# Modulation rows one unit at a time beside the front phase's blocks, and attention's first head loaded and split in pieces

**Trace summary.** One profiled execution on the slowest core, in us unless ns is written; L12 is line 12 of the kernel. 1 busy time (PEld: TensorE's weight loads), 2 busy tenths in 40 slices (PEclk: granted clock), 3 DMA queues, 4 the chain that ended last, 5 costly groups with the idle time before them and its releaser, 6 DMA issues. The chain is left out here.

```text
span 3316.1 us, 44186 instructions
## 1 busy us (share of the span) xinstructions
PE 2958.2 (89%) x16957; PEld 2358.5 (71%) x16957; DVE 2016.9 (61%) x2532; ACT 1032.9 (31%) x1412; POOL 1041.0 (31%) x670
## 2 busy tenths in 40 slices
PE   6999999997969999999999979979934999999991
PEld 3888888885757666766676657868823888888880
DVE  4428374655457777778777745554565455666653
ACT  4311111111433333333333332223412343333433
POOL 0000000000113334333333445412104766666651
PEclk8999999998979999999999999989956999999995
DMA  5212131313430110110110136565403566666656
GB/s 209 102 40 109 67 126 50 111 56 144 139 88 6 25 30 12 26 30 12 26 25 6 56 114 207 168 216 172 145 24 129 183 195 204 201 197 197 206 158 249
DMA packets 137123, 369.87 MB, mean 112 GB/s; under 512 B 19670, under 2 KB 46268, under 8 KB 126556
## 3 DMA queue, kind: packets, MB, share of 16 engines
q1 hardware_dynamic: 97788, 266.28, 24.2%
q0 software_dynamic: 23616, 73.51, 8.2%
q10 hardware_dynamic: 15552, 27.79, 2.3%
HBM read 264.60 MB, written 102.89 MB: 111 GB/s over the span
## 5 line engine op out<-in xcount | busy, mean ns | idle before, releaser
L1262 DVE TENSOR_REDUCE at_mpart<-at_mx 128x2 f32<-128x512 f32 x574 | 369.1, 683 | 167.9 <-PE at_mx L1196 166.6
L1109 ACT ACTIVATE at_w<-at_sc 128x1024 f32<-128x1024 f32 (+1 forms) x296 | 299.0, 1012 | 541.0 <-PE at_sc L1172 511.7
L1150 POOL TENSOR_TENSOR at_part<-at_part,at_w 128x512 f32<-128x512 f32 x224 | 300.7, 1342 | 401.9 <-ACT at_w L1109 398.4
L2240 POOL TENSOR_TENSOR moe_gu_lo<-moe_raw_gu,moe_gu_hi 128x2048 fp32r<-128x2048 f32 x64 | 298.5, 4669 | 108.3 <-ACT moe_gu_hi L2279 107.8
L512 DVE SCALAR_TENSOR_TENSOR fr_r<-fr_r,fr_dw 128x2334 f32<-128x2334 f32 x120 | 318.0, 2650 | 3.9
L373 PE MATMUL fr_po<-hT_hi,fr_w_hi 128*128 128x512 f32 (+1 forms) x800 | 297.5, 372 | 2.2 <-PE fr_tp L373 1.2
L1208 PE MATMUL at_acc<-at_w,V 128*64 128x256 f32 (+1 forms) x2368 | 296.1, 387 | 0.0
L373 PE MATMUL fr_po<-hT_hi,fr_w_lo 128*128 128x512 f32 (+1 forms) x800 | 294.9, 369 | 0.0
L373 PE MATMUL fr_po<-hT_lo,fr_w_hi 128*128 128x512 f32 (+1 forms) x800 | 294.7, 368 | 0.0
L1290 DVE TENSOR_TENSOR at_part<-at_part,at_w 128x512 f32<-128x512 f32 x224 | 261.0, 1165 | 19.7 <-ACT at_w L1109 7.7
L2360 DVE TENSOR_TENSOR moe_d_lo<-moe_raw_d,moe_d_hi 128x1024 fp32r<-128x1024 f32 x64 | 186.6, 2915 | 104.4 <-ACT moe_d_hi L2300 99.7
(11 more groups left out here) (356 smaller groups left out, 6846.0 us busy)
## 6 DMA issues: line engine op xcount, KB each, us to landing
moe_raw_gu<-w_gate_up SPq DMA_DIRECT2D x64, 1024.0 KB
moe_raw_d<-w_down SPq DMA_DIRECT2D x64, 512.0 KB, 3.5
fr_wm<-w_ada_rows POOLq DMA_DIRECT2D x32, 512.0 KB, 4.5
gates_scratch<-fr_r ACTq DMA_DIRECT2D x64, 256.0 KB, 2.0
mx_gates<-gates_scratch SPq DMA_DIRECT2D x64, 256.0 KB, 3.2
fr_raw<-w_in SPq DMA_DIRECT2D x28, 512.0 KB, 4.5
fr_r<-x POOLq DMA_DIRECT2D x18, 512.0 KB, 4.6
raw<-mixed_scratch SPq DMA_DIRECT2D x9, 1024.0 KB, 6.7
```

Of the source, the lines that this page charges most:

```text
L1109: act.activation(w[:, g % NW, :, 0:n], sc[:, 2 * (g % 2):2 * (g % 2) + 2, 0:n], ACT.Exp, scale=SM_SCALE).then_inc(exp_done, 1)
L1150: pool.tensor_tensor(part[:, j % 2, 1, 0:n], before, w[:, g % NW, 1, 0:n], ALU.add).then_inc(add_p, 1)
L1262: dve.tensor_reduce(mpart[:, 2 * half:2 * half + 2, c], max_bank(m, half), AX.X, ALU.max).then_inc(red_done[half], 1)
L2240: pool.tensor_tensor(gu_lo[:, slot], raw_gu[:, slot], gu_hi[:, slot].bitcast(F32), ALU.subtract).then_inc(glo_done, 1)
```

**Timings so far.**

- median of 3 runs: 3317.36 us (3314.8 to 3324.37)
- the profiled execution: 3317.82 us, span 3316.1 us
- TensorE busy: 2958.2 us (89%)
- VectorE busy: 2016.9 us (61%)
- ScalarE, GpSimd busy: 1032.9, 1041.0 us (31%, 31%)
- last row units of the front phase on TensorE: 797.72 us
- first load of the latents phase issued: 811.51 us
- first load of attention issued: 934.30 us
- one gate tile, from the row loads of two tiles in a row: 746.90 to 772.97 us

**Task.**

```python
# per request group: x (n x 1024), n = 2048 (sample) and 256 (prompt)
m = silu(mod_vec) @ w_ada + b_ada                      # 6 x 1024 "modulation rows"
sh1, sc1, g1, sh2, sc2, g2 = split(m, 6)
h = rmsnorm(x, norm1) * (1 + sc1) + sh1
conv_in, q_a, kv_a, k_rope, gate_lin = split(h @ w_in) # w_in: 1024 x 3488
a, b = split(conv_in); v = a * sigmoid(b)              # 512 channels
v = depthwise_conv(v, 31 taps) + dw_b                  # then layernorm, silu, @ w_conv_out
q = rmsnorm(q_a) @ w_qb; ckv = rmsnorm(kv_a)           # latents
attn = softmax(q @ k.T * scale) @ value                # 8 heads, 64 + 32 rotary
x = x + g1 * ((sigmoid(g_conv) * conv_out + sigmoid(g_attn) * attn_out) @ w_out)
x = x + g2 * expert_choice_moe(rmsnorm(x, norm2) * (1 + sc2) + sh2)
```

**Modification.** The 32 row units are spread over 32 places of `ROW_AT`, one in each b tile and two in each gate tile, after a block; the last is in the second gate tile of the last group. VectorE adds rows 0 to 15 and 16 to 31 in the tile that holds unit 15 and unit 31, ahead of that tile's taps. In attention the first head is loaded in eight pieces with a semaphore each, GpSimd instead of VectorE splits their low parts and that of the rotary keys of the second buffer, and TensorE waits for only as many pieces as a step of the first block needs.

```diff
@@ -122,6 +122,7 @@
     OUT = FRONT_OUT + [(j, b) for j in range(2, J) if KINDS[j] in "mg" for b in range(NBL)]
     AT = {jb: n for n, jb in enumerate(OUT)}
     GATES = [j for j in range(J) if KINDS[j] == "g"]
+    ROW_AT = [(j, b) for j in range(J) for b in {"b": (2,), "g": (1, 4)}.get(KINDS[j], ())][:32]
     PO = 3
     with ExitStack() as ctx:
         p = Scope(nc, ctx, "fr")
@@ -433,13 +434,14 @@
                             if b == NBL - 1:
                                 pe.wait_ge(b_done, q + 1)
                                 pe.sem_inc(tile_done, 1)
+                            if (j + 1, b) in ROW_AT:
+                                row_unit(ROW_AT.index((j + 1, b)))
                     elif KINDS[j] in "mg":
                         pe.wait_ge(lo_done, j + 1)
                         for b in range(NBL):
                             single(j, b)
-                        if KINDS[j] == "g":
-                            for n in range(2):
-                                row_unit(2 * GATES.index(j) + n)
+                            if (j, b) in ROW_AT:
+                                row_unit(ROW_AT.index((j, b)))
 
             @block.vector
             def _(dve):
@@ -551,10 +553,12 @@
                             split_lo(j + 1)
                         if KINDS[j] == "g":
                             g = GATES.index(j)
+                            if j == ROW_AT[15][0]:
+                                add_rows(0)
+                            elif j == ROW_AT[31][0]:
+                                add_rows(1)
                             for w in range(8 * (g % 4), min(8 * (g % 4) + 8, TAPS)):
                                 tap(g // 4, w)
-                            if g % 8 == 7:
-                                add_rows(g // 8)
 
 
 def latents_phase(nc, t, V, ident, raw, room, other, wc_hi, wc_lo):
@@ -976,12 +981,13 @@
         mx = p.ps("mx", [P, 2, BLK])
         acc = p.ps("acc", [P, 2, BLK])
         k_ld, q_ld, kpe_ld, o_st = p.sem("k_ld"), p.sem("q_ld"), p.sem("kpe_ld"), p.sems("o_st", 2)
-        hi_piece, lo_piece, kpe_hi, kpe_lo = (p.sem(n) for n in ("hi_piece", "lo_piece", "kpe_hi", "kpe_lo"))
+        hi_piece, lo_piece, lo_first, kpe_hi, kpe_lo = (p.sem(n) for n in ("hi_piece", "lo_piece", "lo_first", "kpe_hi", "kpe_lo"))
         s_mm, exp_done, pv_mm, sum_mm = (p.sem(n) for n in ("s_mm", "exp_done", "pv_mm", "sum_mm"))
         add_d, add_p = p.sem("add_d"), p.sem("add_p")
         m_mm, red_done = p.sems("m_mm", 2), p.sems("red_done", 2)
         mfin_done, tr_done, row_done = (p.sem(n) for n in ("mfin_done", "tr_done", "row_done"))
         o_done, const_done = p.sem("o_done"), p.sem("const_done")
+        first_ld = p.sems("first_ld", PIECES)
         sums_ld, inv_done, inv_st, div_done = (p.sem(n) for n in ("sums_ld", "inv_done", "inv_st", "div_done"))
         w_ld, w_hi_done, w_lo_done = p.sem("w_ld"), p.sem("w_hi_done"), p.sem("w_lo_done")
         SPLITS = [(h, 30) for h in range(1, 5)] + [(H - 1, 6 + 6 * k) for k in range(CT)]
@@ -1000,6 +1006,12 @@
             c = slice((r - 4) * QC, (r - 3) * QC)
             return raw_q[:, c], q_hi[u][0:HQ, c], q_lo[u][:, c]
 
+        def pieces(b, c):
+
+            if b:
+                return PIECES
+            return max(2, FIRST.index(((key_tiles(b, c) + 2) * P - 1) // KC) + 1)
+
         def key_tiles(b, c):
             return 2 * c if b < NB else (PAST + S) // P
 
@@ -1015,12 +1027,23 @@
         with nc.Block() as block:
             @block.sync
             def _(sp):
+                def load_first():
+
+                    for r in FIRST:
+                        if r < 4:
+                            c = slice(r * KC, (r + 1) * KC)
+                            sp.dma_start(raw_k[0:NOPE, c], t["k"][0:NOPE, c]).then_inc(first_ld[r], 16)
+                        else:
+                            c = slice((r - 4) * QC, (r - 3) * QC)
+                            sp.dma_start(raw_q[0:NOPE, c], t["qn"][0:NOPE, c]).then_inc(first_ld[r], 16)
+                            sp.dma_start(raw_q[NOPE:HQ, c], t["qr"][0:ROPE, c]).then_inc(first_ld[r], 16)
+
                 def load(h):
-                    if h:
-                        sp.wait_ge(lo_piece, PIECES * (h - 1) + 4)
+                    if h > 1:
+                        sp.wait_ge(lo_piece, PIECES * (h - 2) + 4)
                     sp.dma_start(raw_k[0:NOPE, :], t["k"][h * NOPE:(h + 1) * NOPE, :]).then_inc(k_ld, 16)
-                    if h:
-                        sp.wait_ge(lo_piece, PIECES * h)
+                    if h > 1:
+                        sp.wait_ge(lo_piece, PIECES * (h - 1))
                     sp.dma_start(raw_q[0:NOPE, :], t["qn"][h * NOPE:(h + 1) * NOPE, :]).then_inc(q_ld, 16)
                     sp.dma_start(raw_q[NOPE:HQ, :], t["qr"][h * ROPE:(h + 1) * ROPE, :]).then_inc(q_ld, 16)
 
@@ -1052,17 +1075,18 @@
 
                 def load_conv():
 
-                    sp.wait_ge(lo_piece, PIECES * H)
+                    sp.wait_ge(lo_piece, PIECES * (H - 1))
                     sp.wait_ge(kpe_lo, 1)
                     for s in range(2):
                         sp.dma_start(raw[:, s * 2 * D:(s + 1) * 2 * D].rearrange("p (k n) -> p k n", k=CT),
                                      t["conv"][:, s * BLK:(s + 1) * BLK].rearrange("(k p) n -> p k n", p=P)).then_inc(c_ld[s], 16)
 
                 sp.dma_start(raw_k[NOPE:HQ, :], t["kpe"]).then_inc(kpe_ld, 16)
-                load(0)
+                load_first()
                 for h in range(H):
                     if h + 1 < H:
                         if h == 0:
+                            sp.wait_ge(lo_first, PIECES)
                             sp.wait_ge(kpe_lo, 1)
                         load(h + 1)
                     if h == H - 1:
@@ -1080,10 +1104,12 @@
             @block.scalar
             def _(act):
                 def split(h, r, rows=slice(0, NOPE)):
-                    if r < 4:
-                        act.wait_ge(k_ld, 16 * h + 16)
+                    if h == 0:
+                        act.wait_ge(first_ld[r], 16 if r < 4 else 32)
+                    elif r < 4:
+                        act.wait_ge(k_ld, 16 * h)
                     else:
-                        act.wait_ge(q_ld, 32 * h + 32)
+                        act.wait_ge(q_ld, 32 * h)
                     src, hi, _ = piece(h % 2, r, rows)
                     act.activation(hi, src, ACT.Copy).then_inc(hi_piece, 1)
 
@@ -1129,6 +1155,15 @@
 
             @block.gpsimd
             def _(pool):
+                for i, r in enumerate(FIRST):
+                    pool.wait_ge(hi_piece, i + 1)
+                    src, hi, lo = piece(0, r, slice(0, HQ))
+                    pool.tensor_tensor(lo, src, hi.bitcast(F32), ALU.subtract).then_inc(lo_first, 1)
+                pool.wait_ge(lo_first, PIECES)
+                pool.wait_ge(kpe_hi, 1)
+                pool.tensor_tensor(k_lo[1][NOPE:HQ, :], raw_k[NOPE:HQ, :], k_hi[1][NOPE:HQ, :].bitcast(F32), ALU.subtract
+                                   ).then_inc(kpe_lo, 1)
+                pool.wait_ge(kpe_lo, 1)
                 for g, (h, b, c) in enumerate(STEPS):
                     if (h, g % PER) in SPLITS:
                         i = SPLITS.index((h, g % PER))
@@ -1160,10 +1195,12 @@
                             pe.wait_ge(red_done[half], LA)
                     if c == 0:
                         pe.wait_ge(row_done, block_of(g) + 1)
-                        if b == 0:
-                            pe.wait_ge(lo_piece, PIECES * h + PIECES)
+                        if b == 0 and h:
+                            pe.wait_ge(lo_piece, PIECES * h)
                             if h == 1:
                                 pe.wait_ge(kpe_lo, 1)
+                    if h == 0 and b < 2:
+                        pe.wait_ge(lo_first, pieces(b, c))
                     for k in range(2):
                         keys = slice((key_tiles(b, c) + k) * P, (key_tiles(b, c) + k + 1) * P)
                         bank = sc[:, 2 * (g % 2) + k, 0:n]
@@ -1182,7 +1219,7 @@
                     h, b, c = STEPS[m]
                     u, tok = h % 2, BLOCKS[b][0]
                     k0 = key_tiles(b, c) * P
-                    pe.wait_ge(hi_piece, PIECES * h + PIECES)
+                    pe.wait_ge(hi_piece, PIECES * h + (PIECES if h else pieces(b, c)))
                     if h == 1 and b == 0 and c == 0:
                         pe.wait_ge(kpe_hi, 1)
                     for half in range(2 if b < NB else 1):
@@ -1250,7 +1287,7 @@
             @block.vector
             def _(dve):
                 def split(h, r, rows=slice(0, NOPE)):
-                    dve.wait_ge(hi_piece, PIECES * h + (r if h else FIRST.index(r)) + 1)
+                    dve.wait_ge(hi_piece, PIECES * h + r + 1)
                     src, hi, lo = piece(h % 2, r, rows)
                     dve.tensor_tensor(lo, src, hi.bitcast(F32), ALU.subtract).then_inc(lo_piece, 1)
 
@@ -1312,11 +1349,6 @@
```

(5 more changed lines are left out.)

**Effect.** Change in run time: +0.67%.

The changed kernel takes 3340.93 us (median of 5 runs, 3338.33 to 3352.4) against 3317.36: a ratio of 1.0067, 95% interval 1.0043 to 1.0092. That is 22 us slower by the ratio, 14 to 31 by its interval. The profiled execution took 3346.11 us, its span 3344.3.

The account below looks back on a forecast made before the run. TensorE, never short of work in the front phase, with VectorE's taps beside it with little room, bounds it; 14 + 3 + 10 - 12.5, about 14 us slower, less a little for uncertainty: 3330 us, 8 in 10 between 3317 and 3340.

Parts of the forecast that it names:

- the side: Whole kernel: slower than before, chance 0.68; within 0.3% had 0.24 and faster 0.08.
- the sum: Whole kernel: 14 + 3 + 10 - 12.5, about 14 us slower.
- The stall of TensorE: Front phase, b tile after the first a block: low weights ready near 508.7, wanted near 494.4; 14 us, some 3 more for clock.
- The tail of the phase: Front phase's end: taps end near 812.6 instead of 788.9, convolution's store 4.6 later; costs 10 us instead of saving 5.
- Attention: Start of attention: first products near 941.6 instead of 949.12, reductions without splits about 5 us less; first score 12 to 13 us sooner.
- VectorE's wait covered by its slack: Front phase rival: the tail saves 5 and attention 12.5, so 3300 us; chance of faster 0.08.

Follow-up runs that it names:

- the five other kernels: Follow-ups: changed kernel with additions behind taps, 0.9961; kernel before with attention part alone 0.9923, single units 1.0057, pairs mid-tile 0.9982, pairs on same output rows 1.0045.

**Why the prediction was right about the side and short on the size.**

The forecast was 3330 us, between 3317 and 3340, slower by more than 0.3%; measured were 3340.93 us, ratio 1.0067 (1.0043 to 1.0092). The side was right. The time came out at the upper end of the range: the median is 0.9 us above it, and 3317.36 x 1.0067 = 3339.6 us is just inside. One cost of 20 us had no term in the sum.

**The main cause.** Two costs of about 20 us each in the front phase outweigh 14.5 us gained in attention. The first: TensorE goes to the row units 32 times instead of 16, and a visit with one unit costs as much as one with two. With the units taken singly and nothing else changed, the kernel was slower by 1.0057 (1.0042 to 1.0073), 19 us, and the front phase ended 20.5 us later. The second: VectorE adds the rows ahead of the taps of the tile in which TensorE computes the last of them. With only that order put back in the changed kernel the ratio fell from 1.0067 to 0.9961, 35 us. Of these, 20 are loss against the kernel before (14 of stall, 6.5 of tail) and 10.5 are the gain that the early rows bring to the end of the phase once VectorE isn't held up; the 4 that are left lie within the intervals.

**The stall of TensorE (forecast 14 us, and 3 for the clock): right, 3 us too large.** With the addition ahead of the taps VectorE waited 25.18 us in the third gate tile of the second group, and the b tile's low weights came at 519.4 where TensorE was ready at 507.1. It waited 12.30 us, and products at the lower clock cost 1.8 more. With the addition behind the taps no such wait was left.

**The tail of the phase, from TensorE's last block to the next phase's first load (forecast 10 us lost instead of 5 gained): right in kind, too large.** The last convolution taps ended 15 us behind TensorE instead of 9 ahead of it, and the tail took 20.4 us instead of 13.9. That is 6.5 lost. The step that was mis-sized is the time behind the last store: the sum let the convolution's store land 4.6 us behind the last tap and then allowed the same change of phase as behind the row stores, 811.51 - 807.4 = 4.1 us, 8.7 in all; measured were 853.28 - 848.0 = 5.3 us. The gain without the delay was mis-sized too: 10.5 us, not 5 (3.4 us of tail with the additions behind the taps).

**The row units (no term in the sum): missed.** The prediction had no price for spreading them out, as if they cost the same wherever and however they stand. A pair at a tile's end costs 0.85 us, one unit there as much, and one unit or a pair in the middle of a tile 1.18. The changed kernel has 14 singles in the middle of gate tiles, 14 at their ends and 4 in b tiles: 14 x 1.18 + 14 x 0.85 + 4 x 1.18 = 33 us, against 16 x 0.85 = 14: 19 to 20 us, with a b tile taken at the cost of the middle of a gate tile. The reason is that the two units of a pair write rows at different partitions (0 and 32, 64 and 96) and run at once. With both directed to partitions 0 and 32 a visit took 2.25 us instead of 1.40, and the kernel before became slower by 1.0045 (1.0029 to 1.0061). The trace before had the sign of it: eight instructions of 591 ns lay in 1.04 us.

The Trainium skill's "TensorE: Matmul & The Clock Gate", section "Packing small matmuls — row/col tiling", says that small products can be placed side by side in the array and run there concurrently, and that the partition at which an output starts picks the column tile; this case's trace agrees, with two units in 1.40 us against one in 1.39.

**Attention (forecast 12.5 us gained): right, a little more.** The first product came 5.96 us after the first load instead of 14.82 (8.9 us), the nine reductions without the splits took 10.97 us instead of 16.58 (5.6 us), and GpSimd's splits were done 4.6 us ahead of the first score. With the attention part alone the kernel ran at 0.9923 (0.9897 to 0.995) of the time before, 17 to 34 us faster, so by the times nothing of the 14.5 us was given back. The loads in pieces and the splits on GpSimd were not run apart; their shares are read from the trace.

**The sum.** 20 + 14 + 6.5 - 14.5 = 26 us; measured were 22 by the ratio (14 to 31), and 28.2 between the profiled executions. In these the front phase lost 41.8 us, the latents phase took 3.3 less (stretches of 20 us had a granted clock of 1.00 after and 0.91 before), attention's start gave 14.5 back, and 4.2 more were lost from the first exponential to the end. Over that last stretch the five other kernels differ from the one before by -1.2 to 4.0 us, by up to 3.0 where attention was not changed; so the 3.3 and the 4.2 look like differences from one execution to the next, though nothing here shows it.

**What was luck.** The costs and gains that the prediction did name come to 14 + 6.5 - 14.5 = 6 us as measured. That is within 0.3% (10 us), and not the clear loss that it forecast: its 14 us had the stall 3 us and the tail 3.5 us too large and attention's gain 2 us too small. The side came out clearly only by the cost of the row units, which it did not name, so that was in part luck. No run has the new order of the additions without the single units; the 6 us are added up from the traces.

The way in which the prediction could have been wrong about the side, VectorE's wait covered by its slack, did not happen: VectorE's slack was 3.5 to 5.4 us a tile and its wait 25.18.

**What to carry to other kernels.**

When an instruction is moved ahead of others in an engine's queue, ask what its operand waits for: an addition of 2.84 us placed ahead of 21 us of ready work left VectorE idle for 25.18 us, and behind that work it held TensorE up nowhere. Small products with outputs at different partitions ran at once here; when such a pair was split to spread it out, each part cost what the pair had. A load in pieces paid where TensorE had nothing else to do: two of eight pieces were enough to start 9 us sooner.

**What the runs showed of the hardware that was not expected.**

- Two row units (eight instructions, outputs at partitions 0, 32, 64 and 96) held TensorE for the same 1.40 us as one (1.39), and about 0.85 us longer (2.25) when the second wrote to the rows of the first.
- A visit in the middle of a gate tile cost 1.18 us, one at its end 0.85, where 0.58 us pass from one product to the next even without a visit (0.23 inside a tile).
- After 12.3 us without work TensorE's products started 0.43 us apart for about 4 us, and 0.23 apart then, with a granted clock of 0.52 in these 4 us.
- The time from the last front block to the next phase's first load fell to 3.4 us when only the gate stores were left; it was 13.9 before.
